# Each weight chunk of a decoder layer loaded as two column halves

## The diff under test

Each chunk is fetched by two transfers instead of one, the first for the columns 0 to 511 and the second for the columns 512 to 1023 of all 128 partitions. A transfer is then 256 KB, with 2048 bytes a row on both sides, and rows 4096 bytes apart in memory. Both add 16 to the slot's semaphore, so whoever waits for a chunk waits for 32 per fill.

```diff
                 before = n - (IN_FLIGHT if n < CHUNKS - AT_END else IN_FLIGHT_AT_END)
                 if before >= 0:
-                    sp.wait_ge(landed[SLOT[before]], 16 * (FILLS[before] + 1))
-                sp.dma_start(raw[SLOT[n]][:], a["w"][n, :, :]).then_inc(landed[SLOT[n]], 16)
+                    sp.wait_ge(landed[SLOT[before]], 32 * (FILLS[before] + 1))
+                for i in range(2):
+                    half = slice(i * CW // 2, (i + 1) * CW // 2)
+                    sp.dma_start(raw[SLOT[n]][:, half], a["w"][n, :, half]).then_inc(landed[SLOT[n]], 16)
...
-                act.wait_ge(landed[SLOT[n]], 16 * (FILLS[n] + 1))
+                act.wait_ge(landed[SLOT[n]], 32 * (FILLS[n] + 1))
                 copy(w_hi[k % HI][:], raw[SLOT[n]][:]).then_inc(hi_made, 1)
...
-                pe.wait_ge(landed[SLOT[n]], 16 * (FILLS[n] + 1))
+                pe.wait_ge(landed[SLOT[n]], 32 * (FILLS[n] + 1))
```

## The computation

```python
mod = silu(cond) @ w_ada + b_ada                     # 2048 x 12288
u = x * (1 + sc1) + sh1
proj = u @ w_in                                      # 2048 x 11272
qa, ka, va, fa, qr, kr, vr, gr, ga, gb = split(proj)
oa = forgetting_attention(qa, ka, va, log_sigmoid(fa + b_f), past)
ob = group_norm(retention(rope(qr), rope(kr), vr, state)) * silu(gr)
merged = sigmoid(ga) * (oa @ w_pa) + sigmoid(gb) * (ob @ w_pb)
x = ln(ALPHA * x + g1 * (merged @ w_o))              # 2048 x 2048
a, b = split((x * (1 + sc2) + sh2) @ w_up)           # 2048 x 11264
h = gelu(causal_dwconv3(a)) * b
x = ln(ALPHA * x + g2 * (h @ w_down))                # 5632 x 2048
```

## The kernel as it stood

| | |
|---|---|
| time, median of 3 runs | 1184.06 us (1164.94 to 1218.98) |
| the profiled execution's own time | 1165.45 us |
| its span, slowest core (all 8: 1155.3 to 1163.6) | 1163.6 us |
| PE busy | 944.6 us (81%) |
| PE weight loads, DVE, ACT, POOL busy | 415.3, 182.2, 185.6, 133.6 us |
| moved by DMA | 373.90 MB, mean 321 GB/s |
| weight chunk, from issue to landing | median 12.6 us |

### Profiler output for the unedited kernel

The page is one execution under the profiler, slowest core; times in us unless marked ns, Lnnn a source line. Parts: engine busy times, 40 slices in busy tenths (PEclk is TensorE's granted clock), DMA queues, the critical chain, the costliest instruction groups (busy, mean ns, idle before and its releaser), DMA issues.

```text
span 1163.6 us, 12967 instructions; the slowest of 8 cores (1155.3 to 1163.6 us)
## 1 busy us (share of the span) xinstructions
PE 944.6 (81%) x4926; PEld 415.3 (36%) x4926; DVE 182.2 (16%) x368; ACT 185.6 (16%) x365; POOL 133.6 (11%) x340
## 2 busy tenths in 40 slices
PE   4568699999999999999997778777777667766775
PEld 0016186565665566666641112111111111111112
DVE  1001122223322221232131103000000000000003
ACT  0001133322222222332221001100000000000002
POOL 3110230201010000120012000211011101110110
PEclk9788989999999999999999999999999999999999
DMA  8999999999999999999999999999999999999896
GB/s 259 329 326 328 323 325 323 322 333 313 325 323 333 324 324 333 322 327 328 324 333 321 319 336 323 332 329 327 331 325 332 329 320 330 329 328 328 284 331 222
DMA packets 104373, 373.90 MB, mean 321 GB/s; under 512 B 12114, under 2 KB 13822, under 8 KB 104184
## 3 DMA queue, kind: packets, MB, share of 16 engines
q1 hardware_dynamic: 103080, 370.08, 97.5%
q0 software_dynamic: 1088, 2.89, 0.9%
q10 hardware_dynamic: 144, 0.11, 0.0%
HBM read 371.19 MB, written 1.84 MB: 321 GB/s over the span
## 4 chain that ended last, share of the span: by engine, by line
DMA 68%; PE 29%; DVE 1%; ACT 1%; issue 1%; SPq 0%; ACTq 0%; DVEq 0%
DMA raw<-in_w 68%; PE bank L1179 27%; PE bank L1290 1%; DVE w_lo L930 1%; PE bank L1185 1%; ACT w_hi L756 1%; DVE r L930 0%; ACT k_swap L756 0%; SPq L518 0%; PE bank L1382 0%; SPq L517 0%; SPq L525 0%; SPq L524 0%; ACT kr L756 0%; DVE rstd L930 0%
## 5 line engine op out<-in xcount | busy, mean ns | idle before, releaser
L1179 PE MATMUL bank<-raw,rows 128*64 128x512 f32 x1152 | 301.6, 619 | 77.8 <-DMA raw<-in_w 74.7
L1179 PE MATMUL bank<-raw,c_silu_of 128*32 128x512 f32 x768 | 159.2, 625 | 48.1 <-DMA raw<-in_w 47.3
L1179 PE MATMUL bank<-u_lo,w_hi 128*128 128x266 f32 x512 | 155.8, 304 | 16.7 <-DVE w_lo L930 16.7
L1179 PEld LDWEIGHTS bank<-raw,rows 128*64 128x64 f32 x1152 | 62.9, 136 | 259.7 <-DMA raw<-in_w 190.8
L1179 PE MATMUL bank<-u_hi,w_lo 128*128 128x266 f32 x512 | 150.2, 293 | 0.0
L1179 PE MATMUL bank<-u_hi,w_hi 128*128 128x266 f32 x512 | 150.1, 293 | 0.0
L1179 PE MATMUL bank<-raw,hidden 128*64 128x512 f32 x352 | 94.7, 616 | 40.2 <-DMA raw<-in_w 39.6
L756 ACT ACTIVATE row_buf<-bank 128x512 f32<-128x512 f32 (+1 forms) x77 | 45.2, 589 | 509.6 <-PE bank L1179 509.6
L1179 PEld LDWEIGHTS bank<-u_lo,w_hi 128*128 128x128 f32 x512 | 100.7, 197 | 61.2 <-issue 53.8
L930 DVE TENSOR_TENSOR w_lo<-raw,w_hi 128x1024 fp32r<-128x1024 f32 x64 | 79.8, 1249 | 239.0 <-ACT w_hi L756 238.1
L980 DVE TENSOR_REDUCE added<-bank 128x168 f32<-128x336 f32 x41 | 20.8, 507 | 521.0 <-PE bank L1290 521.0
(11 more groups left out here) (233 smaller groups left out, 505.2 us busy)
## 6 DMA issues: line engine op xcount, KB each, us to landing
raw<-in_w SPq DMA_DIRECT2D x696, 512.0 KB, 12.6
x<-in_x SPq DMA_DIRECT2D x1, 2128.0 KB, 23.8
consts<-in_consts SPq DMA_DIRECT2D x1, 656.0 KB, 12.8
state<-in_state POOLq DMA_DIRECT2D x1, 512.0 KB, 9.7
out_ret_prompt<-state_p SPq DMA_DIRECT2D x1, 512.0 KB, 7.6
out_ret_sample<-state SPq DMA_DIRECT2D x1, 512.0 KB, 7.9
out_kv_new<-kv_own SPq DMA_DIRECT2D x1, 336.0 KB, 5.7
consts<-in_consts SPq DMA_DIRECT2D x1, 282.0 KB, 15.4
```

The costliest lines, as they stand in the source:

```text
L1179: return nc.tensor.matmul(out, lhsT, rhs, start=start, stop=stop, skip_group_check=True)
```

## Timing with the edit

The kernel now needs 5.3% more time.

| | before | changed |
|---|---|---|
| time, median of 5 runs | 1165.86 us (1163.98 to 1218.98) | 1225.94 us (1225.26 to 1227.63) |
| ratio, with its 95% interval | | 1.0527 (1.0512 to 1.0541) |
| span of the profiled execution, slowest core | 1163.6 us | 1223.5 us |

A forecast was written before the change was run, and what follows sets the result against it. The prediction took the weight stream on full DMA engines to bound the kernel; 14 us for added completion packets, partly hidden behind PE, left about 12 us on 1165, forecast as 1178 us, range 1160 to 1225.

The forecast's parts named there:

- What bounds the kernel: Where the change acts, the weight stream on DMA: 68% of the chain of waits, 328 GB/s at a share of 1.00.
- If the path from memory sets the rate, a packet of half the bytes takes nearly half the time: Weight transfers: doubling data packets to 178,000 of 2048 bytes adds only completions and a small fixed part, given no size.
- The likeliest case: Whole kernel: no change beyond 2%, chance 0.55, with about 12 us added on 1165.
- The average of 176 ns a packet: Queue 1: 97.5% of 16 engines' 1163.6 us spread over 103,080 packets.
- The way in which it could end on the other side: Fixed cost per packet on full DMA engines: 56 + 14 = 70 us, about 1230 us; slower by over 2%: 0.38.
- Completions at 20 ns each, 14 us: DMA engines: 11,136 added completion packets at an estimated 20 ns over 16 engines cost 14 us.
- SyncE has time for 696 more issues at 330 ns each: SyncE: two issues take 0.7 us of the 1.6 us a 512 KB chunk takes, so they fit.
- Part of the cost hides where PE sets the pace: Stretches like 170 to 400 us, PE busy 229.68 of 230 us: some of the 14 us hides, leaving about 12.
- The bytes in flight stay the same: Weight transfers: chunks in flight stay 8, later 5, so the bytes in flight don't change.

## Afterwards

### Why the prediction was wrong

**The main cause.** Halving the rows doubles the packets, each packet has about 9 ns that don't depend on its size, and the 16 DMA engines were already full. With the rows halved but one transfer a chunk kept, the kernel took 1202.59 us against 1154.46 before on the same chip, 48 of the 60 us; with rows of 1024 bytes it took 1300.58 us, 146 us more. The other 12 us or so go with the 696 added transfers, which cost 13.5 us when they were added with whole rows. The medians of the packet records add up alike: 84 ns for 2048 bytes, twice that is 168, against 159 for 4096 bytes, 9 ns x 89,088 / 16 = 50 us.

**What bounds the kernel: right.** It was said to be the weight stream on full DMA engines. The stretch from 730 to 1000 us went from 328 to 310 GB/s at the same share of 1.00, and the whole span followed.

**"If the path from memory sets the rate, a packet of half the bytes takes nearly half the time": the step that failed.** The likeliest case let two packets of 2048 bytes take as long as one of 4096. It named "a small fixed part" but gave it no number, so the 89,000 added data packets stood in its sum at nothing, and it forecast 1178 us. They cost 9 ns each, 50 us an engine. The average of 176 ns a packet, from the queue's share, can't separate a fixed part from a part by size, as it mixes the 4-byte completions, the data and the slow packets. The records by size could. Had the path from memory set the rate, the fixed part would have come out of the time of the slow packets. It didn't: the time of packets above the median was 227.7 us an engine before and 238.9 us after, on core 0. The mean for 4096 bytes of data went from 199.5 ns to 2 x 105.4 = 210.8, and 11.3 x 89,088 / 16 is 63 us. With 6 us for the completions that is 69 us of engine time, of which 50 are the fixed part of the data packets and some 12 are slow packets. The shares of the queues agree: 98.7% of 1163.6 us before, 99.4% of 1223.5 us after, 68 us more, of which about 8 us came out of idle time of the engines.

The Trainium skill, page "DMA: Bandwidth & Descriptors", section "Why small descriptors are slow (HBM only)", names "a fixed ~3-cycle overhead per packet" beside one cycle for each 32 bytes. By that rule an estimate for two packets of 2048 bytes is 2 x 67 cycles against 131, 2.3% more. The measured medians, 168 against 159 ns, are 5.7% more: the rule has the right kind of cost, and the measurement, which decides, puts it at more than double.

**The way in which it could end on the other side: right in mechanism, near in size, partly by luck.** It was a fixed cost of 10 ns a packet that full engines can't hide, with about 1230 us; the kernel took 1225.94. The 10 ns came from no row and measured 9. Its 70 us on 1165 are 1235, not 1230, and they hold 8 us too much for the completions, about as much as the 7 us that it left out, what the added transfers cost beyond their completions. The stated range ended at 1225 us, below the time that this way itself gives. It was weighed at 0.38 where it deserved most of the chance: it rested on engines at a share of 1.00, which was in the rows, while the forecast rested on an assumption about the memory that no row bore out.

**Completions at 20 ns each, 14 us: too high.** No row stood behind the 20 ns. Their packets took 9 ns, 11,136 x 9 / 16 = 6 us.

**SyncE has time for 696 more issues at 330 ns each: not quite.** An issue took 0.65 us in the median, so two took 1.3 of the 1.73 us from chunk to chunk. Two transfers of whole rows a chunk, even and odd partitions, cost 13.5 us over one (1173.9 against 1160.4 us, middle values of two and four executions). 6 of them are completions by the packets' time. The other 7 were not isolated. What stands beside them are issues of up to 3.6 us, where the longest took 1.2 us before, and a share of 6 to 7% of SyncE in the chain that ended last, where it was 0%; that these are the cause is not shown.

**Part of the cost hides where PE sets the pace: wrong.** About 2 us were taken off for it. The stretch of the split chunks, which holds the part where PE had been busy 229.68 of 230 us, grew from 484.8 to 509.2 us, 5.0%, like the rest. The DMA engines had no gap in that part either (share 1.00, 324 GB/s), so the transfers fell behind there as everywhere. Some of it reached PE later: the delay of ScalarE's copies of the split chunks grew by 5.5 us between the 13th and the 31st, but by 12.5 us more up to the 43rd. It was put off and not saved.

**The bytes in flight stay the same: wrong, and of no effect.** About 5.4 chunks were in flight after, 7.7 before. The kernel of before with 5 instead of 8 took 1153.0 us against 1154.46, ratio 0.9995 (0.9984 to 1.0006). And with halved rows in one transfer 7.8 chunks were in flight, and the 48 us were lost all the same.

**The gaps between the rows read in memory** are not the cause either: the changed kernel with each half of a chunk lying together moved the same 306 GB/s and took 1225.9 against 1160.4 us (middle values of five and four executions), 5.6% more. The interval of that ratio is wide, 1.0524 to 1.0703.

Three things stay open: those 7 us; what makes a fifth of the packets slow, which cost 228 us an engine in the kernel of before; and why the changed kernel spent 11 us an engine more on them.

### What to carry to other kernels

Where the DMA engines are full, count packets, not only bytes: take the time of a packet by size from the trace, split it into a fixed part and a part by size, and multiply the fixed part by the packets added over the number of engines. Here that sum alone gives 50 of 60 us. In this kernel rows of 4096 bytes are worth 4% over rows of 2048 and 13% over rows of 1024, and splitting a transfer for no earlier consumer gives nothing in return. A run that is to isolate the number of transfers must keep each one spread over the whole range of partitions.

### What the runs showed of the hardware

- A packet took 9 ns + 0.0366 ns a byte in the median: 9 ns at 4 bytes, 27 at 512, 46 at 1024, 84 at 2048, 159 at 4096. At 4096 bytes that is 25.8 GB/s for one engine without the slow packets, 20.5 with them (mean 199.5 ns).
- The slow packets didn't give way to the fixed cost. Over the 8 cores their time above the median was 222 to 228 us an engine with 4096-byte rows, 211 to 227 with 2048 in one transfer, and 217 to 250 with 1024. It stayed much the same for the same bytes in four times as many packets; that it goes with the bytes is not shown, as no run changed them.
- Two transfers of 64 partitions each, the lower and the upper half, took the kernel to 1442.54 us against 1154.46, with 227 ns for a 4096-byte packet. The same sizes over the even and the odd partitions took 1173.9 us, with 159 ns. The Trainium skill, page "SBUF — State Buffer", section "Door 1: The DMA port swizzle (why `[64,N]` ≈ `[32,N]`)", says that partitions 0 to 63 lie behind only half of the ports. The two runs agree with it: in the slow one each transfer writes to one such half, in the other to partitions of both. The slow one reads its rows without gaps in memory and the other with gaps, so gaps are not what slows it. The ports themselves show in no trace.
- The issue of a transfer on SyncE took 0.33 us in the median with 696 transfers of 128 packets. With 696 of 256 packets it was 0.88 us, and with 1392 of 128 packets 0.65 us: it holds the sequencer when more is asked of the queue. The kernel's time doesn't follow it: over the even and the odd partitions it was 0.58 us with a loss of 13.5 us, in the run of 256 packets 0.88 us with a loss of 48 us, and in the changed kernel 0.65 us with a loss of 60 us.
